# A two-layer hybrid encoder trunk on eight cores: launch order of weights, input and rotary tables, and the loads of the mixed values

## The edit

Five things change. (1) GpSimd issues eight of the twelve pairs of weight tiles at launch, with no wait for x; the other four pairs follow slab 0's normalised values, with slab 1's x between them, which now goes through GpSimd's queue and has eight buffers of its own instead of four used twice. (2) The angle of each rotary table is computed in eleven single steps spread between projection steps, sequence 0's at the head of slab 0, sequence 1's near its end. (3) Slab 0's rotary table is copied from SBUF straight into `CS`; the stores to `rope_d` come at the end of slab 0. (4) GpSimd's fills of constants move from behind the weight issues into the projection of slab 0, and the rotary key's tile moves behind the latent queries; the bias table's loads and exponentials also move. (5) In both wide stages the load of a slab's mixed values becomes a step of its own, `mload`, placed one step behind the last use of its buffer.

```diff
 def project_steps(l, n):
-    if l == 0 and n == 0:
-        one += [(0.0, 0.0, [("bload", 0, 0), ("rope", 1)])]
-    one += [(0.3, 0.0, [("lsum", l, n)])] + z(T_GB + 1) + [(0.15, 0.2, [("lrow", l, n)])] + z(T_GB + 2) + z(T_GB + 3)
-    if l == 0 and n == 0:
-        one += absorb + [(0.0, 1.0, [("sin", 1)])]
-    one += z(T_KR)
+    one += [(0.3, 0.0, [("lsum", l, n)])] + z(T_GB + 1) + [(0.15, 0.2, [("lrow", l, n)] + ([("fills",)] if l == 0 and n == 0 else []))]
+    one += z(T_GB + 2) + z(T_GB + 3)
+    start = l == 0 and n == 0
+    one += absorb if start else z(T_KR)
...
+    if start:
+        two = va[0] + va[1] + norm + va[2] + va[3] + k[0] + ltr + k[1] + lq[0] + lq[1] + k[2] + lq[2] + lq[3] + z(T_KR) + krt[0] + krt[1]
+        two += k[3] + lr[0] + q[0] + q[1] + lr[1] + q[2] + q[3] + g[0] + g[1] + g[2] + g[3]
...
+        if start:
+            squares, sums, row, out = (end - 35, end - 26), (end - 30, end - 21), end - 18, (end - 13, end - 9)
...
+        if start:
+            for k in range(12):
+                steps[k + 1][2].append(("rope", 0, k) if k < 11 else ("sin", 0))
+                steps[end - 32 + k][2].append(("rope", 1, k) if k < 11 else ("sin", 1))
+            steps[end - 19][2].append(("bload", 0, 0))
+            steps[end - 8][2].extend([("bias", 0, 0), ("bload", 0, 1)])
+            steps[end - 1][2].extend([("bias", 0, 1), ("ropeout", 0), ("tables", 0, 1), ("ropeout", 1)])
 def wide_steps(l):
...
+            if c == 7 and (l, n) in ((0, 2), (0, 3), (0, 4), (0, 5), (1, 2), (1, 3)):
+                put(i + 1, ("mload", l, n + 2 if l == 0 else n + 4))
...
 def plan():
-    steps = [("begin",), ("rope", 0), ("sin", 0), ("xsq", 0, 0), ("xsq", 0, 1), ("xsq", 0, 2), ("xsq", 0, 3), ("xsum", 0, 0)]
...
+    steps = [("begin",)] + [("xsq", 0, c) for c in range(4)] + [("xsum", 0, 0)] + [("xsq", 0, c) for c in range(4, 8)]
+    steps += [("xsum", 0, 1), ("xpow", 0, 0), ("xrow", 0, 0)] + [("xout", 0, 0, c) for c in range(8)] + [("w0",)]
 # stage buffers of x
+            if l == 0 and n == 1 and c < 4:
+                return (ONA[:, c * 1024:(c + 1) * 1024] if c < 2 else CKT[:, c - 1, :]).bitcast(F32)
 # GpSimd
                 if kind == "begin":
-                    po.wait_ge(*C.at("x0_1", "sq", 0, 0, 2))
                     input_weights(0, W1_ORDER[:4])
                     latent_weights(0)
-                    input_weights(0, W1_ORDER[4:6])
+                    input_weights(0, W1_ORDER[4:8])
+                elif kind == "w0":
+                    for c in range(4, 8):
+                        po.wait_ge(*C.at("dnorm", 0, 0, c - 4))
+                        second_slab(c)
+                    input_weights(0, W1_ORDER[8:10])
+                    for c in range(4):
+                        second_slab(c)
+                    input_weights(0, W1_ORDER[10:12])
+                    po.dma(wuv[:], w_uv_d[0]).then_inc(*C.landed("wuv", 0))
 # SyncE: slab 0's table straight into CS
+                elif kind == "sin" and s[1] == 0:
+                    sp.wait_ge(*C.at("drope", 0, "neg"))
+                    tab, neg = ONB[0:32, :].bitcast(F32), MXf[0:32, 3072:4096].bitcast(F32)
+                    for q in range(4):
+                        sp.dma(CS[q * 32:(q + 1) * 32, 0, :], tab[:, 512:1024]).then_inc(*C.landed("cs0", 0, 0))
+                    for q in range(4):
+                        sp.dma(CS[q * 32:(q + 1) * 32, 1, :], neg if q % 2 == 0 else tab[:, 0:512]).then_inc(*C.landed("cs1", 0, 0))
...
+                elif kind == "mload":
+                    _, l, n = s
+                    b = HBUF[l][n]
+                    before = [m for m in range(n) if HBUF[l][m] == b]
+                    if before:
+                        sp.wait_ge(*C.at("pwide", "out", l, before[-1], 7))
+                    elif b >= 2:
+                        sp.wait_ge(*C.at("pz", l, NG - 1, T_GA + 3))
+                    else:
+                        sp.wait_ge(*C.at("dmix", l, NG - 1, 3 if b == 0 else 7))
+                    for c in range(8):
+                        sp.wait_ge(*C.at(f"mx{c}", l, n))
+                    sp.dma(mxall(b), mix_d[n].rearrange("p c t -> p (c t)")).then_inc(*C.landed(f"mi{b}", l, n))
                 elif kind == "hload":
...
-                    if k == 0:
-                        for c in range(8):
-                            sp.wait_ge(*C.at(f"mx{c}", l, n))
-                        if before:
-                            sp.wait_ge(*C.at("pwide", "out", l, before[-1], 7))
-                        sp.dma(mxall(b), mix_d[n].rearrange("p c t -> p (c t)")).then_inc(*C.landed(f"mi{b}", l, n))
```

More of the change, by code:

```diff
@@ L323, in project_steps @@
     free = lambda *s: [(0.0, 0.0, list(s))]
[L324 to L327, removed]
+    krt = [free(("krt", l, n, 64 * i)) for i in range(2)]
+    va = [[(1.73, 0.5, [("z", l, n, T_VA + j, 2)])] for j in range(4)]
     k, q, g = ([z(a + c) for c in range(4)] for a in (T_KA, T_QA, T_GA))
[L329 to L336, removed]
+    ltr = [(0.3, 0.5, [("ltr", l, n)])]
+    norm, tables = free(("lnorm", l, n)), free(("tables", l, n + 1)) if n < NG - 1 else []
+    if start:
+        two = va[0] + va[1] + norm + va[2] + va[3] + k[0] + ltr + k[1] + lq[0] + lq[1] + k[2] + lq[2] + lq[3] + z(T_KR) + krt[0] + krt[1]
+        two += k[3] + lr[0] + q[0] + q[1] + lr[1] + q[2] + q[3] + g[0] + g[1] + g[2] + g[3]
+    else:
+        two = va[0] + krt[0] + va[1] + krt[1] + norm + va[2] + va[3]
+        two += k[0] + ltr + k[1] + lq[0] + lq[1] + k[2] + lq[2] + lq[3] + k[3] + lr[0] + q[0] + q[1] + lr[1] + tables + q[2] + q[3]
+        two += g[0] + g[1] + g[2] + g[3]
     steps, cut = one + two, len(one)
@@ L339, in project_steps @@
         end = len(steps)
-        put = {end - 26 + c if c < 4 else end - 14 + c: (0.0, 0.0, ("xout", l, n + 1, c)) for c in range(8)}
-        first = end - 56 if n > 0 else end - 52
+        if start:
+            squares, sums, row, out = (end - 35, end - 26), (end - 30, end - 21), end - 18, (end - 13, end - 9)
+        else:
+            squares, sums, row, out = (end - 56, end - 46), (end - 50, end - 40), end - 36, (end - 26, end - 10)
+        put = {out[c // 4] + c % 4: (0.0, 0.0, ("xout", l, n + 1, c)) for c in range(8)}
         if l == 0:
-            more = {first + 6: ("xsum", n + 1, 1), first + 16: ("xsum", n + 1, 0), first + 17: ("xpow", l, n + 1),
-                    first + 20: ("xrow", l, n + 1)}
+            more = {sums[0]: ("xsum", n + 1, 1), sums[1]: ("xsum", n + 1, 0), sums[1] + 1: ("xpow", l, n + 1), row: ("xrow", l, n + 1)}
             for c in range(4):
-                more[first + c] = ("xsq", n + 1, 4 + c)
-                more[first + 10 + c] = ("xsq", n + 1, c)
+                more[squares[0] + c] = ("xsq", n + 1, 4 + c)
+                more[squares[1] + c] = ("xsq", n + 1, c)
         else:
             more = {end - 46: ("xpow", l, n + 1), end - 43: ("xrow", l, n + 1)}
-        if l == 0 and n == 0:
-            steps[first - 6] = steps[first - 6][:2] + (steps[first - 6][2] + [("xload", 0, 1)],)
         for i, s in more.items():
             put[i] = (0.4 if s[0] == "xsum" else 0.1, 0.5 if s[0] == "xsq" else 0.2, s)
+        if start:
[5 more added lines that the diff above has]
+            steps[end - 1][2].extend([("bias", 0, 1), ("ropeout", 0), ("tables", 0, 1), ("ropeout", 1)])
         for i, (pe, act, s) in put.items():
@@ L412, in wide_steps @@
                     put(i + 3 + 5 * k, ("w1", k))
+            if l == 1 and n < 2:
+                put(i + 1, ("mload", 1, n + 4))
             if l == 1:
@@ L419, in wide_steps @@
     out = [("bload", 1, 0)] if l == 0 else []
-    out += [("emb", l, 1)] + [("hload", l, 3, k) for k in range(4)]
+    out += [("emb", l, 1)] + [("mload", l, 3)] + [("hload", l, 3, k) for k in range(4)]
     for i in sorted(later):
@@ L426, in plan @@
 def plan():
-    steps = [("begin",), ("rope", 0), ("sin", 0), ("xsq", 0, 0), ("xsq", 0, 1), ("xsq", 0, 2), ("xsq", 0, 3), ("xsum", 0, 0)]
-    steps += [("xsq", 0, 4), ("xsq", 0, 5), ("xsq", 0, 6), ("xsq", 0, 7), ("xsum", 0, 1), ("xpow", 0, 0), ("xrow", 0, 0)]
-    steps += [("xout", 0, 0, c) for c in range(8)] + [("tables", 0, 0)]
+    steps = [("begin",)] + [("xsq", 0, c) for c in range(4)] + [("xsum", 0, 0)] + [("xsq", 0, c) for c in range(4, 8)]
+    steps += [("xsum", 0, 1), ("xpow", 0, 0), ("xrow", 0, 0)] + [("xout", 0, 0, c) for c in range(8)] + [("w0",)]
     for l in range(2):
@@ L442, in plan @@
         ta, tb = attention_steps(l, NG - 1)
-        steps += [("w2", l, 1), ("emb", l, 0)] + [("hload", l, n, k) for n in (0, 1) for k in range(4)]
+        steps += [("w2", l, 1), ("emb", l, 0)] + [s for n in (0, 1) for s in [("mload", l, n)] + [("hload", l, n, k) for k in range(4)]]
         out0 = [(1.73, 1.0, [("out", l, 0, c), ("hcast", l, 0, c)]) for c in range(8)]
@@ L453, in plan @@
         rest = pace.fill(ta[len(ta) // 2:], out0, False)
-        pace.out += [("hload", l, 2, k) for k in range(4)]
```

(85 more changed lines are left out.)

28 lines of the change are left out of this document (3 added, 25 removed).

## What the kernel has to compute

```python
def reference(x, p, positions, ...):
    cos, sin = rope_tables(positions, 64)
    h = x                                           # (16, 2048, 1024) f32
    for i in range(2):
        xn = rmsnorm(h, norm_mix[i])
        z = xn @ w_in[i]                            # q_a k_a v_a gate_a | c_q c_kv k_rope gate_b
        # A: 8 heads of 64, each 64-frame chunk sees itself and the 8 chunks before, with a clipped bias table
        o_a = chunked_relpos_attention(q_a, k_a, v_a, rel_bias[i])
        # B: 4 heads, low-rank q and kv, rotary part shared over heads, block-causal mask
        o_b = mla_attention(c_q, c_kv, k_rope_raw, g_q[i], w_uq[i], g_kv[i], w_ukv[i], cos, sin)
        mixed = jnp.concatenate([o_a * silu(gate_a), o_b * silu(gate_b)], axis=-1)
        h = h + mixed @ w_out[i]
        gate = sigmoid(rmsnorm(h, norm_ple[i]) @ w_pg[i] + b_pg[i])
        h = h + (p[i] @ w_pe[i]) * gate
    return rmsnorm(h, norm_final)
```

## Where the time went without the edit

| what | value |
|---|---|
| device time, median of 3 | 2138.73 us (2135.88 to 2231.78) |
| the profiled execution: its own time | 2140.75 us |
| the profiled execution: span of its slowest core (core 4) | 2139.2 us |
| spans of its eight cores | 2120.1 to 2139.2 us |
| TensorE busy | 1928.7 us, 90% |
| VectorE, ScalarE, GpSimd busy | 1258.6, 1231.3, 163.3 us |
| mean granted TensorE clock, core 4 | 0.977 |

### One profiled run, no edit

The page is one execution under the profiler, slowest core; times in us unless marked ns, Lnnn a source line. Parts: engine busy times, 40 slices in busy tenths (PEclk is TensorE's granted clock), DMA queues, the critical chain, the costliest instruction groups (busy, mean ns, idle before and its releaser), DMA issues.

```text
span 2139.2 us, 36671 instructions; the slowest of 8 cores (2120.1 to 2139.2 us)
## 1 busy us (share of the span) xinstructions
PE 1928.7 (90%) x14265; PEld 1050.4 (49%) x14532; DVE 1258.6 (59%) x2725; ACT 1231.3 (58%) x2333; POOL 163.3 (8%) x408
## 2 busy tenths in 40 slices
PE   3689899998999989998889889999988999999996
PEld 1344555554455555444444455556445554555453
DVE  3366565546666443664476656463765645367878
ACT  2264765766567565755543465757437465666564
POOL 4000000000000000000020000000000000000000
PEclk9799999999999999999999999999999999999998
DMA  8522121212211084467842111110121206345533
GB/s 171 124 80 84 36 85 40 68 38 75 82 53 50 11 202 127 137 166 183 226 143 67 53 55 60 32 56 31 58 77 33 57 29 144 125 123 176 171 98 121
DMA packets 85756, 200.47 MB, mean 94 GB/s; under 512 B 9692, under 2 KB 26832, under 8 KB 83024
## 3 DMA queue, kind: packets, MB, share of 16 engines
q1 hardware_dynamic: 76656, 170.33, 24.2%
q0 software_dynamic: 8928, 27.79, 7.8%
HBM read 173.84 MB, written 52.03 MB: 106 GB/s over the span
## 4 chain that ended last, share of the span: by engine, by line
PE 67%; DVE 13%; ACT 10%; DMA 6%; issue 4%; POOL 0%; SPq 0%; POOLq 0%; another core or an unknown queue 0%; DVEq 0%; ACTq 0%
PE psa L101 66%; ACT sb_pt L108 6%; ACT sb_sc L108 2%; DMA sb_xs<-x 2%; DVE sb_pt L112 2%; DVE sb_sg L120 2%; DMA sb_qb<-mixd 1%; PE psa L104 1%; DVE sb_sc L112 1%; DVE sb_qa L123 1%; DVE sb_hb L120 1%; DVE sb_pt L120 1%; DVE sb_ona L112 1%; ACT sb_sq L108 1%; DVE sb_mx L120 1%
## 5 line engine op out<-in xcount | busy, mean ns | idle before, releaser
L108 ACT ACTIVATE sb_pt<-psa 128x512 bf16<-128x512 f32 (+2 forms) x1248 | 612.1, 552 | 148.5 <-PE psa L101 139.1
L101 PE MATMUL psa<-sb_hb,sb_w 128*128 128x512 bf16 x2494 | 607.2, 384 | 52.6 <-DVE sb_sg L120 22.8
L101 PEld LDWEIGHTS psa<-sb_hb,sb_w 128*128 128x128 bf16 x2560 | 243.4, 99 | 326.7 <-issue 35.6
L101 PE MATMUL psa<-sb_qb,sb_ckt 128*128 128x512 bf16 (+3 forms) x1208 | 325.0, 349 | 13.8 <-DVE sb_mx L120 4.5
L112 DVE TENSOR_TENSOR sb_pt<-sb_pt,sb_eb 128x256 bf16<-128x256 bf16 (+2 forms) x608 | 179.1, 297 | 259.8 <-ACT sb_pt L108 252.0
L101 PE MATMUL psa<-sb_ckvt,sb_pt 128*128 128x129 bf16 x2176 | 225.0, 221 | 3.5 <-DVE sb_rcs L117 1.4
L101 PEld LDWEIGHTS psa<-sb_ckvt,sb_pt 128*128 128x128 bf16 x2176 | 169.7, 98 | 100.5 <-issue 3.0
L101 PE MATMUL psa<-sb_qa,sb_ka 128*128 128x256 bf16 (+3 forms) x854 | 202.7, 300 | 12.2 <-ACT sb_pt L108 9.1
L101 PE MATMUL psa<-sb_w,sb_hb 128*128 128x512 bf16 x883 | 210.2, 382 | 2.5 <-ACT sb_va L108 1.0
L101 PE MATMUL psa<-sb_va,sb_pt 128*128 128x65 bf16 x2240 | 169.2, 195 | 41.5 <-DVE sb_ona L112 29.8
L101 PEld LDWEIGHTS psa<-sb_va,sb_pt 128*128 128x128 bf16 x2240 | 136.7, 99 | 125.0 <-DVE sb_pt L112 43.4
(11 more groups left out here) (156 smaller groups left out, 2556.4 us busy)
## 6 DMA issues: line engine op xcount, KB each, us to landing
sb_xs<-x SPq DMA_DIRECT2D x84, 256.0 KB, 3.3
mixd<-sb_mx SPq DMA_DIRECT2D x128, 128.0 KB, 1.9
sb_xs<-h SPq DMA_DIRECT2D x56, 256.0 KB, 4.8
sb_w<-w_in POOLq DMA_DIRECT2D x24, 512.0 KB, 14.8
sb_rb<-rows SPq DMA_DIRECT2D x38, 256.0 KB, 3.5
sb_cs<-ropes SPq DMA_DIRECT2D x32, 256.0 KB
sb_w<-h SPq DMA_DIRECT2D x16, 512.0 KB, 10.3
y<-sb_w SPq DMA_DIRECT2D x16, 512.0 KB, 2.7
```

Source lines behind the costliest of these rows:

```text
L101: return self.place(lambda h: h.matmul(out, lhsT=lhsT, rhs=rhs, start=start, stop=stop, skip_group_check=skip))
L108: return self.place(lambda h: h.activation(out=out, in_=in_, func=func, scale=scale))
```

## Timing with the edit

Change in run time: -1.3%.

The changed kernel takes 2111.68 us (median), the kernel before 2138.20 us measured beside it; the ratio is 0.9866, 95% interval 0.9832 to 0.9899. That is 26.5 us less. The spans of the changed kernel's eight cores have a mean of 2100.3 us. The profiled execution took 2111.4 us; its slowest core, now core 6, spans 2109.9 us, and the eight spans run from 2091.4 to 2109.9 us.

The account below looks back on a forecast made before the run. The prediction held that TensorE is starved in the first slab, 25.4 us and 4.1 us without work. The start's -21 us and the mixed values' -10 us sum to -31 of 2139: 2108 us, range 2088 to 2130.

Parts of the forecast that it names:

- The long waits of the first slab go, 25 us, and the third, 4 us: First slab: TensorE's waits of 6.39 and 19.00 us go, -25 us, and 4.13 us in slab 0's banded attention, -4 us.
- The long waits end with transfers: First slab: TensorE's long waits, 25.4 us and 4.1 us without work, were said to end with transfers.
- The first matmul comes 6 us later: Start of slab 0: x shares engines with the weights, lands 8 to 15 us later; first matmul at 36 us, +6 us.
- some us: Start of slab 0: some us come back because the angles and sine no longer stand ahead of the squares.
- The weights' 12 us head start matters: At the start: the change starts the weights 12 us earlier, named beside taking the blocking load of slab 1's x away.
- From there the weights stay ahead: First slab, after the first matmul at 36 us: the weights stay ahead; no size of its own.
- VectorE, with the second table amid the last evictions, costs 3 us: End of the first slab: VectorE now makes the second table amid the slab's last evictions, +3 us.
- Fewer matmuls at the low clock, 1 us: At the start: a gain of 1 us for matmuls at the low clock, -1 us in the sum.
- The early loads of mixed values win 10 us: Layer 0: early loads remove most of the 11.2 us that TensorE waits for the mixed values, -10 us.
- off the path: Fills and rotation stores were said to move off the path; no size was given.
- -21 us forecast for the start: Sum at the start: -25 and -4 for waits, +6 later start, +3 VectorE, -1 low clock: -21 us.

## Review

### Why the prediction was right, and which of its steps were not

The forecast was 2108 us in a range of 2088 to 2130 us; the kernel takes 2111.68 us. The main cause of the gain is that slab 1's x no longer blocks slab 0. Before, ScalarE waited 26.91 us for this x in its program order, with an eviction (a result that ScalarE takes out of PSUM) and a row copy behind it that TensorE needed, and TensorE stood 19.00 us. Now ScalarE comes to the squares at 60.88 us and waits for nothing. With the squares alone moved forward again TensorE stood 14.0 us (mean of the cores), slab 0's attention began 14.1 us later, and the kernel took 2123.20 us, ratio 0.9916 (0.9896 to 0.9936) against 0.9866 (0.9832 to 0.9899) for the whole change.

The steps of the forecast, one by one:

- *The long waits of the first slab go, 25 us, and the third, 4 us.* They went: the waits of 6.39, 19.00 and 4.13 us became 0.70, nothing and 1.09 us. From the first matmul to slab 0's attention the kernel needs 71.3 us, not 94.6 us: 23.3 us won, where the terms for this stretch (-25, -4, +3 and -1) gave 27.
- *The long waits end with transfers.* True of the 19.00 us and, by way of the bias table's load, of the 4.13 us; wrong for the 6.39 us. There GpSimd waited 8.04 us for VectorE, which was computing the angle of the second rotary table, eleven steps in one block from 43.70 to 50.03 us, ahead of the sums of the latent norm. The change spreads these steps, so the wait went for a reason that the forecast did not name. No run put it back alone.
- *The first matmul comes 6 us later, because slab 0's x shares the DMA engines with the weights and lands 8 to 15 us later.* This term missed: it came at 25.4 us, 2.3 us earlier (means of the cores). The last squares of x, which start when it has landed, begin at 19.20 us (core 6); in the old kernel x had landed at about 17 us, 12.7 us after its issue, so x lands some 2 us later and not 8 to 15. The sharing is real. With the early launch alone in the old kernel the last squares began at 30.27 us (core 2) and the first matmul at 35.8 us, 8.1 us later; with the launch held back in the new kernel at 12.98 us (core 0) and 21.7 us, 3.7 us earlier. The two kernels that launch at once differ by 10.4 us in the first matmul, and by 11 us in the landing of x, though both issue their weights from 2.3 us on. On SyncE's queue the new one has x ahead of the positions, not behind the first of them; that this order makes the difference is likely and was not tried alone. The term called "some us", the angles and the sine out of the way, is real too: in the old kernel x had landed, and the squares still began only at 19.29 us, behind the sine. The Trainium skill, *DMA: Bandwidth & Descriptors*, section "Queues, rings and completion order", says that each DMA engine takes the queues it has work for in turn, a packet at a time. The trace agrees that neither queue shuts the other out: between 8 and 26 us core 6 moved 705 packets from the weights' queue and 449 from SyncE's.
- *The weights' 12 us head start matters.* It was named as part of the gain, and this was wrong. Alone in the old kernel it made the time 0.2% longer (1.0019, 1.0008 to 1.0031). With the wait put back in the new kernel, which holds the weights for 7.7 us longer, the time was 2109.60 us, ratio 0.9841 (0.9822 to 0.9861), which the whole change's 0.9866 (0.9832 to 0.9899) does not beat.
- *From there the weights stay ahead.* Nearly: one core of eight, core 6, waited for a pair of weights, 1.74 us.
- *VectorE, with the second table amid the last evictions, costs 3 us.* About right: 3.40 us before the row transpose at 76.78 us in core 6, 0.6 to 3.5 us in the eight cores, 2.6 us in the mean.
- *Fewer matmuls at the low clock, 1 us.* About right: TensorE's busy time in this stretch fell by 1.6 us (60.4 to 58.9 us), with the granted clock at 0.98 in place of 0.85.
- *The early loads of mixed values win 10 us.* The stage from the first gate product to layer 1 took 258.4 us before and takes 248.1 us, 10.3 us less. With these loads alone put back it took 257.1 us, TensorE waited for one of them for 6.4 us again, and the kernel took 2118.51 us, ratio 0.9900 (0.9876 to 0.9923). So the cause is right; the size owes something to luck. The 11.2 us of waits that the forecast started from were those of core 4, the most of any core; the mean is 7.6 us, and the other 2.6 us came off TensorE's busy time, with the granted clock at 0.99 in place of 0.97. In layer 1, where the loads were moved too, TensorE waited for none of them before, and nothing was won.

A further term was missing: a new wait. The rotary stores were called off the path. They had been moved to the end of slab 0, in SyncE's program order, ahead of the loads of slab 2's x, so 24 stores and a table load hold SyncE for some 13.5 us. ScalarE then stands 5.75 us for that x in the middle of slab 0's attention, and TensorE 5.48 us behind it (core 6). Between slab 0's attention and slab 1 the new kernel needs 5.1 us more than the old. With the loads put ahead of the stores this stretch shrank from 45.2 to 38.4 us.

The clock does not explain these 5.1 us: it falls around the wait, but it fell at the same place before. These are the rows, core 6 of the changed kernel and core 4 of the kernel before (us, busy time of each engine, granted clock, DMA share, GB/s):

```profile
100.00:120.00 20.00, 14.00 (x124) 7.79 (x125) 7.18 (x27) 11.13 (x26) 0.89 (x6) 0.83 0.52 157
120.00:140.00 20.00, 15.14 (x121) 8.38 (x119) 7.82 (x24) 13.67 (x32) 0.73 (x5) 0.83 0.20 67
```

So the sum came out (-21 us forecast for the start, -20.5 us measured; -10 and -10.3 us for the mixed values) by luck in part, because errors cancelled: the first matmul was 8.3 us better than forecast, the stretch behind it won 3.7 us less, and 5.1 us went into a wait that was not foreseen. The traces' means give 30.4 us in all, the median times 26.5 us. The two profiled executions differ by 29.4 us in their own times; the one of the kernel before, 2140.75 us, was 3 us above its median.

What stays open is how the 23.3 us divide. Moving the squares back returned 14.1 us of them. It left two other things in place: slab 1's x lands early enough for ScalarE to go on at 59 us and not at 73 us, and the two shorter waits are gone, which by the trace are 8.7 us (6.39 to 0.70, 4.13 to 1.09 us). None of these was put back alone; their causes are read from the trace and not shown by a run.

### What to carry to other kernels

When an engine stands in order before a load, ask first what is behind it in that engine's program: here the squares of a later slab, moved behind work that was ready, were worth some 11 to 14 us, and an earlier launch of the weights nothing. An early launch of bulk loads shares the DMA engines with what the first matmul needs, and here that cost as much as it won, or more; time it alone before counting it. Ask of each wait separately what ends it: of three waits in one stretch here, one ended with the load of x, one with a block of VectorE's arithmetic and one with the load of a table. And work that is moved off a path still occupies its issuing engine: look at what that engine issues next, and who waits for that.

### What the runs showed that was not expected

- Holding the weights back by 7.7 us, until half of x had landed, cost nothing, though their queue took some 43 us of all sixteen DMA engines in the first 130 us of the kernel before: the first matmul then came 3.7 us earlier, and the matmuls caught short waits of 3.12 and 1.25 us for weights (core 0).
- The 256 KB of slab 1's x that SyncE issued first, behind twelve rotary stores and beside the weights, took 42.4 us from the start of their issue to landing in the kernel before. Between 31 and 40 us (core 4; packets, MB, share of sixteen engines) the weights' queue moved 606 packets and SyncE's queue 404:

```profile
q0 software_dynamic: 606, 1.29, 85.0%
q1 hardware_dynamic: 404, 0.58, 20.4%
issues: line engine op xcount, KB each, median us to landing
sb_xs<-x SPq DMA_DIRECT2D x1, 256.0 KB, 42.4
```

Such a load takes 3.3 us in the median over the whole kernel. With 40% of the packets, as in this window, it would take some 8 us; that is an estimate from these two figures, and far less than 42.4 us. SyncE's issue of this load and the three behind it stretched over 20.90 us, and the rotary stores stood ahead of them; which of the two held the x was not tried.
